# Moving combines and late gathers behind a weight product, an overflow body written once, and channel sums on GpSimd, in a two-layer mixture-of-experts trunk

### What is the reference?

```python
def diff_attention(...):      # layer 0's mixer: q, k, v = h @ w_in; two softmaxes per head, o @ w_out
def conformer_conv(h, w_in, b_in, dw_w, dw_b, ln_g, ln_b, w_out, b_out):   # layer 1's mixer
    a, g = jnp.split(h @ w_in + b_in, 2, axis=-1)
    u = a * jax.nn.sigmoid(g)
    u = lax.conv_general_dilated(u, dw_w[:, None, :], window_strides=(1,),
        padding=[(CONV_WIDTH - 1, 0)], feature_group_count=D, ...) + dw_b      # width 31, causal
    u = jax.nn.silu(layer_norm(u, ln_g, ln_b))      # mean and variance over the 1024 channels
    return u @ w_out + b_out

def hier_moe(h, w_rg, b_rg, w_re, b_re, w_gate, w_up, w_down):
    g_p, g_idx = lax.top_k(softmax(t @ w_rg + b_rg), 1)            # one group of 4
    e_top, e_idx = lax.top_k(logits of that group's 8 experts, 2)  # two experts of it
    w = g_p * jax.nn.softmax(e_top, axis=-1)
    combine = jnp.sum(jax.nn.one_hot(flat_id, N_EXPERTS) * w[..., None], axis=1)
    for e in range(N_EXPERTS):                                     # 32 experts, 1024 -> 512 -> 1024
        hid = jax.nn.silu(t @ w_gate[e]) * (t @ w_up[e])
        y = y + combine[:, e:e + 1] * (hid @ w_down[e])

# reference: x is (1, 256, 1024) float32, two layers
for i in range(2):
    x = x + (diff_attention if i == 0 else conformer_conv)(rms_norm(x, ...), ...)
    x = x + hier_moe(rms_norm(x, ffn_norm[i]), ...)
```

### Which lines change?

Four things are done. The combine of a pair stands behind the next expert's gate product instead of ahead of it; fills 4, 5 and 7 stand behind a gate product and fills 6 and 8 behind a down product, and fills 4 and 5 go to other PSUM banks. The overflow body on TensorE has one part of an expert in its loop instead of four written out, each added to x by itself, and the count that decides whether it is entered is loaded behind the first six steps. GpSimd adds six tiles of the convolution into one, and TensorE sums that tile and two others instead of eight. Two scratch views change places. The other engines' waits follow the new counts.

```diff
--- before.py
+++ after.py
@@ -33,10 +33,12 @@
 SLOTS = 64
 PICKS = 2 * T
 BETWEEN = 504
-FILLS = ((0, 0, 4, 5), (0, 4, 6, 6), (0, 6, 8, 7), (1, 0, 4, 5), (1, 4, 8, 6), (2, 0, 4, 6), (2, 4, 8, 6),
+FILLS = ((0, 0, 4, 5), (0, 4, 6, 6), (0, 6, 8, 7), (1, 0, 4, 5), (1, 4, 8, 0), (2, 0, 4, 1), (2, 4, 8, 6),
          (3, 0, 4, 6), (3, 4, 8, 6))
 ACT_FILL = 1
 STEP_FILL = {2: 5, 3: 6, 4: 7, 5: 8}
+FILL_AFTER_GATE = {1: 4, 2: 5, 4: 7}
+FILL_AFTER_DOWN = {3: 6, 5: 8}
 EPS = 1e-6
 LAMBDA_INIT = 0.2
 BIG = 1e30
@@ -49,6 +51,7 @@
 SPREAD = T + PACK * (STEPS - 1)
 SPREAD_BANKS = (0, 2, 3, 4)
 MEAN_BANK, VAR_BANK = 1, 4
+PRESUMMED = (1, 0, 4, 2, 3, 6)
 
 SCRATCH = 8384
 RING = 9
@@ -174,8 +177,8 @@
 
         after_route = scratch[:, SCRATCH - PICKS * NT - 1024:]
         moe["selw"] = after_route[:, 0:T].rearrange("q (a b c) -> q a b c", a=NT, b=2)
-        moe["outs"] = after_route[:, T:T + D]
-        moe["hidT"] = after_route[:, T + D:T + D + T].rearrange("q (a b) -> q a b", a=FC)
+        moe["hidT"] = after_route[:, T:2 * T].rearrange("q (a b) -> q a b", a=FC)
+        moe["outs"] = after_route[:, 2 * T:2 * T + D]
         moe["last_hidT"] = moe["xg"][:, 0, 0:T].rearrange("q (a b) -> q a b", a=FC)
         moe["combT"] = [router_w[:, l].rearrange("q c e -> q (c e)")[:, 0:T] for l in range(2)]
         ovf = carve([("wg", KC, P), ("wu", KC, P), ("wd", D), ("silu", T), ("hid", T)])
@@ -604,21 +607,17 @@
                         pe.wait_ge(C["dve_conv"], DVE_CONV.index(j) + 1)
                     else:
                         pe.wait_ge(C["pool_conv"], {1: 1, 4: 2}[j])
-                    return pe.matmul(psum[:, MEAN_BANK, 0:T], ones, conv["cv"][:, j, :], start=(j == 0),
+                    return pe.matmul(psum[:, MEAN_BANK, 0:T], ones, conv["cv"][:, j, :], start=(j == 5),
                                      stop=(j == KC - 1))
 
-                for j in range(3):
-                    add_to_mean(j)
                 packed_taps(PE_CONV[0])
                 spread(PE_CONV[1], (C["spread_out"], PACK))
-                for j in range(3, 5):
-                    add_to_mean(j)
                 packed_taps(PE_CONV[1])
 
                 add_to_mean(5).then_inc(piece_used, 2)
-                for j in PE_CONV:
-                    mm = add_to_mean(j)
-                mm.then_inc(C["sum"], 1)
+                pe.wait_ge(C["pool_step"], sum(PRODUCTS) - 2 + len(PRESUMMED) - 1)
+                pe.matmul(psum[:, MEAN_BANK, 0:T], ones, conv["acc"][:, 0, :], start=False, stop=False)
+                add_to_mean(PE_CONV[1]).then_inc(C["sum"], 1)
                 for j in range(KC):
                     pe.wait_ge(C["squared"], j + 1)
                     mm = pe.matmul(psum[:, VAR_BANK, 0:T], ones, conv["sq"][:, j, :], start=(j == 0), stop=(j == KC - 1))
@@ -764,10 +763,10 @@
                                                stop=(f == FC - 1))
                         mm.then_inc(*((last_down_half, 1) if n == 0 else (piece_used, 1)))
 
-                def combine(pair, first=False):
-
-                    pe.wait_ge(m["combT"], pair + 1)
-                    pe.wait_ge(m["outs"], 4 * pair + 4)
+                def combine(pairs, first=False):
+
+                    pe.wait_ge(m["combT"], pairs)
+                    pe.wait_ge(m["outs"], 4 * pairs)
                     for t in range(NT):
                         for hf in range(2):
                             mm = pe.matmul(psum[:, 2 * hf + t, :], moe["combT"][l][:, t * P:(t + 1) * P],
@@ -792,23 +791,30 @@
 
                     e, at, lap = 6 * i + (k + 1), base + 2 + 3 * k, 2 * i
                     rows_in, bank = moe["xw"][:, (k + 1) % 2], both_bank(k + 1)
-                    if isinstance(i, int) and e in STEP_FILL:
-                        pe.wait_ge(m["xg_dve"], STEP_FILL[e] - 1)
-                        pe.wait_ge(m["sel"], FILLS[STEP_FILL[e]][0] + 1)
-                        gather(STEP_FILL[e])
+                    unrolled = isinstance(i, int)
                     pe.wait_ge(m["xw"], e)
                     up(at, lap, rows_in, bank, 0, {KC // 2: lambda: turn_after_fill(i, e)})
+                    if k % 2 == 0 and not (unrolled and e < 3):
+                        combine(3 * i + k // 2, first=unrolled and e == 3)
+                    if unrolled and e in FILL_AFTER_GATE:
+                        n = FILL_AFTER_GATE[e]
+                        pe.wait_ge(m["sel"], FILLS[n][0] + 1)
+                        if FILLS[n][3] == 6:
+                            pe.wait_ge(m["hidT"], e)
+                        gather(n)
                     down(e - 1, k % 2 == 1, at + 1, lap)
+                    if unrolled and e in FILL_AFTER_DOWN:
+                        gather(FILL_AFTER_DOWN[e])
                     if k % 2 == 1:
+                        if unrolled and e == 4:
+                            pe.wait_ge(m["xg_dve"], 7)
                         turn_combine(3 * i + k // 2)
                     up(at + 2, lap, rows_in, bank, 256)
-                    if k % 2 == 1:
-                        combine(3 * i + k // 2, first=isinstance(i, int) and i == 0 and k == 1)
 
                 def turn_after_fill(i, e):
 
-                    if isinstance(i, int) and e <= len(STEP_FILL) + 1:
-                        pe.wait_ge(m["xg_dve"], e + 3)
+                    if isinstance(i, int) and e - 1 in FILL_AFTER_DOWN:
+                        pe.wait_ge(m["xg_dve"], FILL_AFTER_DOWN[e - 1])
                     turn_hidden(e - 1)
 
                 keep_awake(2)
@@ -824,9 +830,9 @@
                 pe.wait_ge(m["sel"], 2)
                 gather(3)
                 up(base + 1, 0, first_in, both_bank(0), 256)
-                gather(4)
                 for k in range(6):
                     step(0, k)
+                late = pe.value_load(flag_i[0:1, l:l + 1], min_val=0, max_val=T)
                 with pe.Fori(1, 5) as i:
                     for k in range(6):
                         step(i, k)
@@ -836,6 +842,7 @@
                 pe.wait_ge(m["xw"], e)
                 up(at, 0, rows_in, bank, 0, {KC // 2: lambda: turn_hidden(e - 1)},
                    hT[:].rearrange("q c k -> q (c k)").rearrange("q (c f) -> q c f", c=KC // 2))
+                combine(EXPERTS // 2 - 1)
                 up(at + 1, 0, rows_in, bank, 256)
                 pe.wait_ge(m["hidT"], e)
                 turn_combine(EXPERTS // 2 - 1)
@@ -849,8 +856,6 @@
                 last_combine(EXPERTS // 2 - 1)
 
 
-                pe.wait_ge(m["flag"], 1)
-                late = pe.value_load(flag_i[0:1, l:l + 1], min_val=0, max_val=T)
                 with pe.If(late > SLOTS):
 
                     pe.wait_ge(m["ov_added"], 1)
@@ -860,23 +865,21 @@
                                               ident)
                     mm.then_inc(m["ov_gu"], 1)
                     pe.wait_ge(m["ov_hid"], 1)
-                    with pe.Fori(0, EXPERTS) as e:
-                        pe.wait_ge(m["ov_added"], 4 * e + 1)
-                        for f in range(FC):
-                            pe.wait_ge(m["ov_loaded"], 48 * (FC * e + f + 1))
-                            for bank, wt in ((4, "wg"), (5, "wu")):
-                                for c in range(KC):
-                                    mm = pe.matmul(psum[:, bank, 0:T], ovf[wt][:, c, :], hT[:, c, :], start=(c == 0),
-                                                   stop=(c == KC - 1))
-                            mm.then_inc(m["ov_gu"], 1)
-                            pe.wait_ge(m["ov_hid"], FC * e + f + 2)
-                            for t in range(NT):
-                                for n in range(2):
-                                    mm = pe.matmul(psum[:, 2 * t + n, :], ovf["hid"][:, t * P:(t + 1) * P],
-                                                   ovf["wd"][:, n * 512:(n + 1) * 512], start=(f == 0),
-                                                   stop=(f == FC - 1))
-                            mm.then_inc(m["ov_freed"], 1)
-                    pe.wait_ge(m["ov_added"], 4 * EXPERTS + 1)
+                    with pe.Fori(0, EXPERTS * FC) as n:
+                        pe.wait_ge(m["ov_loaded"], 48 * n + 48)
+                        for bank, wt in ((4, "wg"), (5, "wu")):
+                            for c in range(KC):
+                                mm = pe.matmul(psum[:, bank, 0:T], ovf[wt][:, c, :], hT[:, c, :], start=(c == 0),
+                                               stop=(c == KC - 1))
+                        mm.then_inc(m["ov_gu"], 1)
+                        pe.wait_ge(m["ov_hid"], n + 2)
+                        pe.wait_ge(m["ov_added"], 4 * n + 1)
+                        for t in range(NT):
+                            for hf in range(2):
+                                mm = pe.matmul(psum[:, 2 * t + hf, :], ovf["hid"][:, t * P:(t + 1) * P],
+                                               ovf["wd"][:, hf * 512:(hf + 1) * 512], start=True, stop=True)
+                        mm.then_inc(m["ov_freed"], 1)
```

(33 more changed lines are left out.)

### Where does the old version spend its time?

The page is one execution under the profiler, slowest core; times in us unless marked ns, Lnnn a source line. Parts: engine busy times, 40 slices in busy tenths (PEclk is TensorE's granted clock), DMA queues, the critical chain, the costliest instruction groups (busy, mean ns, idle before and its releaser), DMA issues.

```text
span 1213.1 us, 19323 instructions
## 1 busy us (share of the span) xinstructions
PE 1152.9 (95%) x8085; PEld 657.2 (54%) x8085; DVE 296.2 (24%) x786; ACT 267.4 (22%) x605; POOL 47.7 (4%) x51
## 2 busy tenths in 40 slices
PE   7998999999999999999989999999999999998898
PEld 3444476555555554444458856755555555444444
DVE  3365352111111111111138944411111111111111
ACT  2257431111111111111133653011111111111111
POOL 0000000020000000000003800000000000000000
PEclk9998999999999999999989999999999999999999
DMA  9893129999999999999999234699999999999995
GB/s 336 278 340 152 68 106 373 424 392 427 426 428 428 427 430 427 431 427 430 427 393 384 101 139 174 261 421 420 429 425 428 428 428 430 428 428 428 428 428 213
DMA packets 56852, 436.50 MB, mean 360 GB/s; under 512 B 18264, under 2 KB 18752, under 8 KB 31968
## 3 DMA queue, kind: packets, MB, share of 16 engines
q1 hardware_dynamic: 55552, 434.01, 86.6%
q10 hardware_dynamic: 576, 1.05, 0.2%
q0 software_dynamic: 672, 0.71, 0.2%
HBM read 434.70 MB, written 1.05 MB: 359 GB/s over the span
## 4 chain that ended last, share of the span: by engine, by line
PE 75%; DMA 20%; DVE 2%; ACT 2%; issue 1%; SPq 0%; DVEq 0%
PE psum L713 29%; DMA ring<-in_moe_w_up 20%; PE psum L746 12%; PE psum L773 7%; PE psum L509 6%; PE psum L590 5%; PE psum L692 3%; PE psum L531 2%; PE psum L637 2%; PE psum L723 2%; PE psum L424 1%; PE psum L731 1%; PE psum L575 1%; PE psum L397 1%; PE psum L762 1%
## 5 line engine op out<-in xcount | busy, mean ns | idle before, releaser
L713 PE MATMUL psum<-ring,scratch 128*64 128x256 f32 x4064 | 472.6, 381 | 22.8 <-DMA ring<-in_moe_w_gate 13.3
L713 PEld LDWEIGHTS psum<-ring,scratch 128*64 128x64 f32 x4064 | 283.2, 137 | 190.4 <-issue 50.7
L746 PE MATMUL psum<-ring,scratch 128*64 128x512 f32 x992 | 224.4, 593 | 8.2 <-DMA ring<-in_moe_w_down 8.2
L1565 DVE TENSOR_TENSOR scratch<-scratch,psum 128x256 f32<-128x256 f32 x64 | 38.6, 603 | 514.3 <-ACT scratch L1114 514.3
L1126 ACT ACTIVATE scratch<-psum 64x512 f32<-64x512 f32 x124 | 73.4, 592 | 301.5 <-PE psum L746 300.0
L746 PEld LDWEIGHTS psum<-ring,scratch 128*64 128x64 f32 x992 | 70.3, 137 | 125.3 <-issue 118.3
L773 PE MATMUL psum<-scratch,router_w 128*128 128x512 f32 x240 | 111.0, 605 | 0.0
L509 PE MATMUL psum<-ring,hT 128*128 128x512 f32 x192 | 88.2, 611 | 1.6 <-DVE hT L1204 1.6
L1119 ACT ACTIVATE scratch<-psum 128x256 f32<-128x256 f32 x64 | 24.6, 384 | 265.7 <-PE psum L723 265.7
L773 PEld LDWEIGHTS psum<-scratch,router_w 128*128 128x128 f32 x240 | 43.1, 189 | 54.6 <-issue 54.6
L1114 ACT ACTIVATE scratch<-psum 128x256 f32<-128x256 f32 x64 | 24.6, 384 | 190.1 <-PE psum L713 190.1
(11 more groups left out here) (202 smaller groups left out, 661.6 us busy)
## 6 DMA issues: line engine op xcount, KB each, us to landing
ring<-in_moe_w_up SPq DMA_DIRECT2D x64, 2048.0 KB, 28.0
ring<-in_moe_w_down SPq DMA_DIRECT2D x64, 2048.0 KB, 28.6
ring<-in_moe_w_gate SPq DMA_DIRECT2D x62, 2048.0 KB, 25.2
ring<-in_diff_w_in SPq DMA_DIRECT2D x5, 2048.0 KB, 19.7
ring<-in_conv_w_in SPq DMA_DIRECT2D x4, 2048.0 KB, 29.3
ring<-in_diff_w_out SPq DMA_DIRECT2D x2, 2048.0 KB, 16.5
ring<-in_conv_w_out SPq DMA_DIRECT2D x2, 2048.0 KB, 20.3
ring<-in_diff_w_in SPq DMA_DIRECT2D x2, 1024.0 KB, 7.6
```

The lines of the kernel that those rows point to most:

```text
L713: mm = pe.matmul(psum[hf * SLOTS:(hf + 1) * SLOTS, bank, col:col + 256], rows_in[:, c, :], w[:, c, hf * 256:(hf + 1) * 256], start=(c == 0 ...
L746: mm = pe.matmul(psum[hf * SLOTS:(hf + 1) * SLOTS, 5, :], moe["hidT"][:, f, :], w[:, f, hf * 512:(hf + 1) * 512], start=(f == 0), stop=(f ...
L1565: V.tensor_tensor(moe["hid"].rearrange("q c k -> q k c"), moe["silu"].rearrange("q (k c) -> q k c", c=FC), psum[:, bank, 256:512].rearrang ...
```

### What were the times without the change?

| what | value |
|---|---|
| median time of the runs | 1211.68 us |
| span of the profiled execution | 1213.1 us |
| TensorE busy | 1152.9 us (95%) |
| VectorE, ScalarE, GpSimd busy | 296.2, 267.4, 47.7 us |
| read from memory | 434.7 MB |
| first gate product of the experts, layer 0, ends at | 182.25 us |
| experts of layer 0 end, last down product | 621.3 us |
| last normalised rows ahead of the convolution written at | 629.14 us |
| convolution's last eviction by GpSimd ends | 700.22 us |
| sum for the mean complete | 708.98 us |
| ends of layer 1's first gate and up products | 766.33, 771.91 us |
| ends of the gate products of layer 1's experts 1, 3, 5 | 777.97, 807.80, 837.63 us |
| TensorE first waits for a piece in layer 0, in layer 1 | 441.9, 1025.9 us |

### What was expected?

Buffer releases that starve the 428 GB/s weight queue were taken to bound the expert stages; 4.0 (order) + 2.0 (gap) + 1.8 (convolution) = 7.8 us off, giving 1204.2 us, 8 in 10 between 1200.5 and 1208.5.

### Did it help?

Change in run time: -0.77%.

Six runs of the kernel after have a median of 1203.51 us (1202.70 to 1204.99), six of the kernel before, on the same chips, 1212.85 us. The ratio is 0.9923, with a 95% interval from 0.9912 to 0.9934: 0.77% or 9.3 us faster. The two profiled executions lie 11.9 us apart (1213.1 and 1201.2 us), 2.6 us more than the medians; so their rows say where the time went, and the timed runs say how much.

What follows compares the result with a forecast made beforehand.

Steps and rivals of the forecast that it cites:

- least certain term: Gap between first experts and convolution, TensorE idle 5.94 us: early count load and shorter overflow body should give back 2 us.
- The load of the count: Between first experts and convolution: loading the overflow count early, together with a shorter body, should give back 2 us.
- The order in the expert stages: Both expert stages: moving gathers and combines behind the gate frees buffers earlier, gaining 2.0 us each, 4.0 in all.
- The channel sum: Convolution: means leave TensorE's chain, ScalarE's second-spread eviction then shows, leaving about 1.8 us; GpSimd ends near 704.3, before last taps.
- The way to the other side: Expert stages: in-stream count load and later gathers hold buffers back about 2 us a stage, GpSimd late, for 1215 us.

### Why was the prediction right, and where it was off?

The forecast was 1204.2 us, between 1200.5 and 1208.5, 7.8 us faster; measured were 1203.51 us and 9.3 us.

**The main cause** is TensorE's overflow body, which is never entered with these inputs: written once instead of in four parts, it gave back about 5 of the 9.3 us. The new places of the combines and gathers gave 3 to 3.5 us, and the shorter channel sum at most the rest. Putting the four-part body back into the finished kernel alone brought the time from 1203.51 to 1208.42 us, and writing it once alone in the kernel before gave a ratio of 0.9945 (0.9923 to 0.9967). The forecast gave 2 us to two things together, the body and the load of the count that decides on its entry, and called this its least certain term; this is the term that was mis-sized. Two things make up the 5 us in the traces. First, with the body alone changed, the stretch from the last combine of the first experts to the transposes fell from 9.66 to 6.53 us, 3.1 us and not 2, since the transposes of the first half of the rows could go as soon as that half was ready, and the forecast counted mainly from the second half. Second, the time from the last combine of the second experts to the end of the kernel fell from 9.29 to 7.43 us; the forecast had no term for it. In the finished kernel, where the count is loaded early, the long body costs 2.3 us in the first place (6.54 and 8.80 us) and 3.0 in the second (7.50 and 10.54).

The clock came on top by chance. In the kernel before, TensorE was idle for 5.94 us and then ran at its lower clock from 630 to 640 us, and the convolution's weight products took 53.54 us; in the kernel after they took 51.97. The forecast left this out too, but it is no steady part of the long body's price: of six traces with a long body only two show it (53.54 and 53.41 us), the other four took 51.89 or 51.97 us after 5.05 to 7.53 us of idleness.

The mechanism of the gap is seen in the records. In the five kernels with the four-part body (before, count early, order alone, channel sum alone, and the finished one with the body put back) a piece of instructions finishes arriving at 629.45, 631.33, 629.01, 629.42 and 626.10 us, and the first transposes follow at 630.93, 632.82, 630.50, 630.94 and 627.60, 1.48 to 1.52 us later in each. With the body twice as long two pieces come, the later at 632.13, and the transposes start 1.7 us behind it. With the short body in the finished kernel the piece comes at 624.97, before the rows are ready; with the short body alone it comes at 631.86, when the first transposes have already run. Whose instructions a piece holds is not recorded, so the link rests on these distances and on the runs. The Trainium skill, page "Runtime: NRT & Kernel Launch", section "Instruction fetch mechanics", says that a taken branch to code outside what the sequencer holds forces a fetch before execution goes on; the traces agree, with the 1.5 us from arrival to the first transposes beside it. The same section takes it as a reason to unroll fully. Here the measurement decides the other way for a body that is skipped: written out four times it cost about 5 us, written once it cost nothing that shows.

At the kernel's end the long body costs by another way. With it a piece of instructions is in flight beside the output, and one of the 16 DMA engines finishes its part of the output late: in the kernel before, the output's last packet ends 8.41 us behind the last combine, in the kernel after, where no piece comes, 6.70 us. The kernel ends 0.8 to 0.9 us behind that packet in all eight traces. That the late engine is the one that carried the piece is argued from the timing.

**The load of the count** was one half of the suspicion in the forecast. Loading it early alone shortened the stretch by 0.9 us with the long body, and by nothing with the short one (6.53 us late, 6.54 early). The whole change would have had nearly the same without it, as far as the traces show. Timed alone it gained 3.5 us (ratio 0.9969, 0.9947 to 0.9991), but the kernel with the load, the order and the channel sum changed and the long body left gained 4.2 us, and order and channel sum alone gained 3.5 and 1.0, which leaves nothing for it that the runs could show.

**The order in the expert stages** was forecast at 2.0 us in each, from when buffers come free: the queue starves where a gather or a combine stands ahead of a gate. The mechanism was right and the size somewhat large. Between kernels with the old and the new order, first gate product to last combine, the means differ by 1.5 us in either stage; timed alone it was 3.5 us faster (ratio 0.9971, 0.9959 to 0.9983). The releases after the change bear the reckoning out. With 4.9 us, the time of a piece, taken off for each piece that comes earlier in the second stage, they are 758.2 for the first gate, 758.9 for the first up piece and 757.9, 754.9 and 755.7 for the gates of experts 1, 3 and 5, so that the latest stands 0.7 us behind the first where it had stood 2.7 behind. That the queue doesn't reach 428 GB/s at once even so (418 GB/s in one early stretch of ten microseconds, 388 in the other) may be part of what the forecast took for gained; no run separates it.

**The channel sum** was forecast at 1.8 us and took 1.76 us out of the chain, by the steps that were given: two sums leave it, ScalarE's last eviction shows in their place, GpSimd is done at 696.7 us, 1.3 us before TensorE's last packed taps end. Timed alone the gain is 1.0 us with an interval that holds zero. In the traces of this part alone and of the finished kernel 1.4 us are lost again at a lower clock, around the next gathers (53.64 and 53.68 us from the sum of squares to the next gate product, against 52.26 before); the finished kernel with the long body put back doesn't lose them (52.27).

**The way to the other side** did not come: neither the count's load inside the stream nor the later gathers held buffers back (in the finished kernel TensorE waits 0.2 us in all between 745 and 850 us). That the total came within 1.5 us of the forecast is partly luck, as the errors partly cancelled: 1 us too much for the order, 3 too little for the body.

### What carries over to other kernels?

Code that is skipped is not free: what stands behind a long body may have to be fetched, and in the middle of a kernel this shows as idle time that ends with "issue", or under the name of an engine that had long been done, while a piece of the instruction queue lands just ahead of the next instruction. Look for it at every jump over a rarely used body, and write such a body as a small loop. At the end of the kernel look at the output's queue instead: one engine that finishes late beside a piece of instructions. The small body has a price where it is entered, which no run here measures: VectorE then adds to x four times for an expert instead of once. Where a stream of weights bounds a stage, subtract the time of one piece for each release in turn: the latest result tells which release starves the queue, and work that stands ahead of it can move behind it, here without a cost that the traces show.

### What did the runs show of the hardware that was not expected?

- The fetch behind a jump cost 3.1 us of TensorE's time in the gap (2.3 with the count loaded early), although the piece itself (16 KB: 0.62 MB in 38 pieces) is on its way for 1.1 us. From its arrival to the next matmul it was 1.5 us in all five traces with the long body.
- An instruction piece that comes beside the output's stores goes with a late end: the bulk of the stores was done 6.66 us behind the last combine, and the last packets, on one engine's share, ended at 8.41; without such a piece all were done by 6.70.
- An idle stretch can have a second price. TensorE's granted clock was 0.50 (1.2 GHz) from 630 to 640 us after the gap of 5.94 us, 0.66 as a mean from 625 to 630 us and then 1.00 after that of 2.82 us, and 1.00 throughout in the kernel with the body alone, whose idle time was 2.80 us. The Trainium skill, page "TensorE: Matmul & The Clock Gate", section "Part 1: The HAM clock gate (the "warmup" mystery)", has the lower level as the state of an idle array and activity as what lifts it; the traces agree where TensorE had been idle, with these numbers. The length of the low stretch varies: after a similar gap of 5.91 us, in the kernel with the order alone, the clock was back at 1.00 from 636 us.
- Between kernels of the same code up to that place the clock dips differently: the first gathers of layer 0 took 3.81 us in the kernel before, and 4.71, 4.79 and 4.80 us in three kernels that are the same up to there. TensorE had been idle for only 0.24 us shortly before. In the eight traces the first gate product of layer 0 starts anywhere from 177.59 to 181.41 us, though nothing ahead of it was changed; differences of a few microseconds between single traces can come from there alone.
